# Rows of an expert stage that are served ahead of its loop, put elsewhere; loads and stores of the sync queue put elsewhere

### What does this kernel compute?

```
def decoder_layer(x, ...):
    h = rmsnorm(x, norm_mix);  q, k, v, z, xbc, dt = split(h @ w_in)
    o = rmsnorm(differential_attention(q, k, v), subln) * (1 - lam0)
    y = rmsnorm(ssd_scan(silu(causal_conv(xbc)), dt, ...) * silu(z), ssm_norm)
    x = x + concat(o, y) @ w_out                       # stage "out", 16 tiles of w_out
    x = x + cross_attention(rmsnorm(x, norm_x), mem_k, mem_v) @ wo_x      # stage "wo"
    t = rmsnorm(x, norm_ffn)
    q = (t @ peer_wq); s = q . keys                    # stage "peer", 8 heads, 128 keys twice
    eid, g = the 16 best of 128 x 128 experts per head, softmax of their scores
    act = gelu(einsum('td,thkd->thk', t, u_tab[eid]))
    return x + einsum('thk,thkd->td', g * act, v_tab[eid])
```

### What does the change do?

Nineteen rows more are served ahead of the loop, so 315 instead of 334 stay in it. They are not all new places of the same kind:

- preparation of the second group: 5 rows (none before)
- out: 27 rows instead of 32, one after chunk 13 and none after chunks 14 and 15
- after the norm ahead of cross attention and after the one ahead of the peer heads: 3 rows each (none before)
- wo: 13 rows instead of 16
- gate stage: 4 rows instead of 3 after each of the eight later heads, and 14 instead of 6 after the last gates

The second half of the gates begins after up tile 25 instead of 22 and ends at the same tile 36, and the first half is spread over 21 tiles instead of 18. Ahead of the load of up tile 39 go two down loads instead of four; the other two go behind the first load of gates. In the sync queue of the second group the loads of memory keys, memory values and peer keys, which stood together at out tile 8, stand at tiles 6, 10 and 13, and the stores of `ssm_p` and `conv_p`, which stood at out tile 5, stand at peer tiles 1 and 4.

```diff
--- before.py
+++ after.py
@@ -985,7 +985,7 @@
                 act.wait_ge(s_rowc, 2)
                 act.dma_start(rows_d, turned8[0:2 * SG * TS, :]).then_inc(s_rowd, 16)
 
-        def prepare_dve(dve, o, gi):
+        def prepare_dve(dve, o, gi, rows=0):
             r, cols, n0 = slice(0, SH), COLS[gi], 6 * gi
             dve.wait_ge(s_omix, AH * gi + AH)
             stored(dve, gi, AH)
@@ -1015,9 +1015,12 @@
                 m = dve.tensor_scalar(dtw[r, c], acs[r, c], -1.0, acs[r, (b + 1) * P - 1:(b + 1) * P],
                                       ALU.mult, ALU.add)
                 o.last(m) if b < NB - 1 else m.then_inc(s_dtn, 1)
+            rows_dve(dve, o, rows)
             for j in range(4):
                 been_read(dve, gi, "bc", 0, j)
                 convolve(o, dve, gi, NP_ + j, bc[:, j, :])
+                if j < 3:
+                    rows_dve(dve, o, rows)
             dve.wait_ge(s_dtT, gi + 1)
             dve.tensor_copy(cols2[:, :, :, :].rearrange("p a b c -> p (a b c)"), ptr[:, 0:2 * NB * SH]).then_inc(s_dtn, 1)
 
@@ -1975,11 +1979,12 @@
 
 
         ROWS = 4 * P + 2 * XT
-        R_ATT, R_SSD, R_CROSS, R_WO = (1, 1, 1, 1, 2, 1), (1, 1, 2, 1), 4, 16
-        R_OUT = (2,) * DC
-        R_SEL, R_GATE, R_LAST = 3, 1, 6
-        OUT_END = AH * sum(R_ATT) + NP_ * sum(R_SSD) + sum(R_OUT)
-        HEADS_END = OUT_END + XH * R_CROSS + R_WO + PH // 2
+        R_ATT, R_PREP, R_SSD = (1, 1, 1, 1, 2, 1), 1, (1, 1, 2, 1)
+        R_NORM, R_CROSS, R_WO = 3, 4, 13
+        R_OUT = (2,) * 13 + (1, 0, 0)
+        R_SEL, R_GATE, R_LAST = 4, 1, 14
+        OUT_END = AH * sum(R_ATT) + 5 * R_PREP + NP_ * sum(R_SSD) + sum(R_OUT)
+        HEADS_END = OUT_END + R_NORM + XH * R_CROSS + R_WO + R_NORM + PH // 2
         BEFORE = HEADS_END + PH * R_SEL + (NQ - NQ_HALF) // 2 * R_GATE + R_LAST
         assert OUT_END - sum(R_OUT) < P <= OUT_END and BEFORE < 2 * P
         row_at = [0]
@@ -2516,12 +2521,14 @@
             sp.dma_start(far[3, 0:XT], gate[1][0:XT, :]).then_inc(s_spill, 16)
             for j in range(2, EARLY):
                 if j == EARLY - 1:
-                    for n in range(4):
-                        down_load(sp, n)
+                    down_load(sp, 0)
+                    down_load(sp, 1)
                 up_load(sp, j)
                 if j == EG:
                     extra_choices(sp)
             gate_load(sp, 0)
+            down_load(sp, 2)
+            down_load(sp, 3)
             gate_load(sp, 1)
             later_load(sp)
             up_load(sp, EARLY)
@@ -2539,15 +2546,15 @@
                 sp.wait_ge(s_ev, EN * (EN - 1) + 4 * (k + 1))
                 sp.dma_start(a["y_d"][:, 4 * k:4 * (k + 1), :], xb[:, 4 * k:4 * (k + 1), :]).then_inc(s_out, 16)
 
-        FLAT = {2: 0, 22: 1}
-        LAST_GATES = EARLY - 4
+        FLAT_B, LAST_GATES = 25, EARLY - 4
+        FLAT = {2: 0, FLAT_B: 1}
 
         def chunks(j):
 
             def upto(k):
-                if k < 22:
-                    return NQ_HALF * min(max(k - 3, 0), 18) // 18
-                return NQ_HALF + (NQ - NQ_HALF) * min(k - 22, LAST_GATES - 22) // (LAST_GATES - 22)
+                if k < FLAT_B:
+                    return NQ_HALF * min(max(k - 3, 0), FLAT_B - 4) // (FLAT_B - 4)
+                return NQ_HALF + (NQ - NQ_HALF) * min(k - FLAT_B, LAST_GATES - FLAT_B) // (LAST_GATES - FLAT_B)
             return range(upto(j - 1), upto(j))
 
         LATE = 2
@@ -2687,16 +2694,19 @@
                         load_far(sp, g)
                     if t == first + 3 * g + 6:
                         store_kv(sp, 1, g)
-                if t == TILE[1, "out", 5, 0]:
-                    sp.wait_ge(s_ymix, 2 * NP_)
-                    sp.dma_start(a["ssm_p"].rearrange("s p t -> p s t"), hsave[:, :, :]).then_inc(s_hout, 16)
-                    sp.dma_start(a["conv_p"], tail[:, :, :]).then_inc(s_hout, 16)
-                if t == TILE[1, "out", 8, 0]:
+                if t == TILE[1, "out", 6, 0]:
                     sp.wait_ge(s_mixed_all, 2 * NP_ + 1)
                     sp.wait_ge(s_xout, 48 * XH)
                     sp.dma_start(kall[:, :, :], a["mk_out"].rearrange("c p t -> p c t")).then_inc(s_mem_b, 16)
+                if t == TILE[1, "out", 10, 0]:
                     sp.dma_start(vall[:, :, :], mv_d.rearrange("c p t -> p c t")).then_inc(s_mem_b, 16)
+                if t == TILE[1, "out", 13, 0]:
                     sp.dma_start(pks[:, :, :], a["keys"]).then_inc(s_keys, 16)
+                if t == TILE[1, "peer", 1, 0]:
+                    sp.wait_ge(s_ymix, 2 * NP_)
+                    sp.dma_start(a["ssm_p"].rearrange("s p t -> p s t"), hsave[:, :, :]).then_inc(s_hout, 16)
+                if t == TILE[1, "peer", 4, 0]:
+                    sp.dma_start(a["conv_p"], tail[:, :, :]).then_inc(s_hout, 16)
             experts_sp(sp)
             sp.wait_ge(s_y0, 32)
             sp.wait_ge(s_hout, 32)
@@ -2841,7 +2851,7 @@
                         samples_dve(dve, o)
                         pick8_dve(dve, o, 1)
                         o.renew()
-                prepare_dve(dve, o, gi)
+                prepare_dve(dve, o, gi, R_PREP if gi else 0)
                 o.renew()
                 for i in range(NP_ + 1):
                     pairs_dve(dve, o, gi, i, i < NP_, i > 0, R_SSD)
@@ -2869,6 +2879,8 @@
                     add_square(dve, o, "out", DC - 1)
                 dve.sem_inc(s_sq, 1)
                 norm_dve(dve, o, N_X[gi], X[gi], H[gi], "norm_x", COLS[gi])
+                if gi:
+                    rows_dve(dve, o, R_NORM)
                 o.renew()
                 if gi == 0:
                     cross_dve(dve, o)
```

### What did one profiled run look like?

One profiled execution on the slowest core, in us unless ns is written; L12 is line 12 of the kernel. 1 busy time (PEld: TensorE's weight loads), 2 busy tenths in 40 slices (PEclk: granted clock), 3 DMA queues, 4 the chain that ended last, 5 costly groups with the idle time before them and its releaser, 6 DMA issues.

```text
span 3497.4 us, 40989 instructions
## 1 busy us (share of the span) xinstructions
PE 3238.8 (93%) x15778; PEld 2795.6 (80%) x15778; DVE 2211.0 (63%) x3796; ACT 544.4 (16%) x1301; POOL 768.4 (22%) x688
## 2 busy tenths in 40 slices
PE   8989989999898988669999798999999999999999
PEld 6866668878776767547888687999999999999888
DVE  3234665167885986689786598566666566666664
ACT  2221210202231310211456300000000000000000
POOL 0102210001231323330221123222222222222331
PEclk9999999999998999789999999999999999999999
DMA  4538874436896989774788989999999999999997
GB/s 180 189 111 299 285 291 157 170 131 259 350 400 217 385 341 418 309 315 146 285 328 306 339 311 380 419 419 419 419 418 415 390 418 418 419 416 418 391 392 271
DMA packets 226003, 1131.90 MB, mean 324 GB/s; under 512 B 24850, under 2 KB 68082, under 8 KB 116866
## 3 DMA queue, kind: packets, MB, share of 16 engines
q0 software_dynamic: 93776, 631.45, 45.4%
q1 hardware_dynamic: 98962, 481.57, 35.6%
q10 hardware_dynamic: 33072, 16.27, 1.6%
HBM read 1093.54 MB, written 35.64 MB: 323 GB/s over the span
## 4 chain that ended last, share of the span: by engine, by line
PE 71%; DVE 12%; DMA 10%; issue 3%; ACT 2%; POOL 1%; SPq 1%; POOLq 0%; DVEq 0%; another core or an unknown queue 0%; ACTq 0%
PE pst L2307 22%; PE pj L2339 22%; PE pj L342 20%; DMA gs<-in_peer_u,arena 3%; DVE wide L2255 2%; DVE gs L2243 2%; DMA ring<-in_w 1%; DMA arena<-in_down 1%; DMA out_ssm_s<-arena 1%; DMA gates<-mix 1%; PE pj L1899 1%; DMA xb<-in_cache_v 1%; POOL gs L2293 1%; PE pov L2425 1%; DMA arena<-in_state_ssm 1%
## 5 line engine op out<-in xcount | busy, mean ns | idle before, releaser
L2307 PE MATMUL pst<-hb,ring 128*128 128x248 f32 x4096 | 887.9, 376 | 20.7 <-DMA ring<-in_up 16.9
L2307 PEld LDWEIGHTS pst<-hb,ring 128*128 128x128 f32 x4096 | 783.4, 192 | 101.4 <-DMA ring<-in_up 17.9
L2243 DVE CUSTOM_DVE_ANT_0 gs<-gs,wide 128x2048 f32<-128x2048 f32 x272 | 623.4, 2292 | 252.9 <-DMA gs<-in_peer_u,arena 247.7
L2255 DVE SCALAR_TENSOR_TENSOR wide<-gs,arena,wide 128x2048 f32<-128x2048 f32 x271 | 637.1, 2351 | 220.8 <-DMA gs<-in_peer_v,arena 213.5
L2293 POOL DMA_INDIRECT gs<-in_peer_v,arena x272 | 363.6, 1337 | 1018.0 <-DVE wide L2255 949.8
L2339 PE MATMUL pj<-arena 128*128 128x248 f32 x2560 | 556.2, 377 | 26.5 <-DVE xb L2348 17.4
L2339 PEld LDWEIGHTS pj<-arena 128*128 128x128 f32 x2560 | 492.3, 193 | 80.9 <-issue 18.8
L2293 POOL DMA_INDIRECT gs<-in_peer_u,arena x272 | 323.5, 1189 | 990.9 <-DVE arena L2243 812.2
L342 PE MATMUL pj<-hb,ring 128*128 128x256 f32 x2048 | 475.9, 387 | 4.4 <-DVE hb L276 3.2
L342 PEld LDWEIGHTS pj<-hb,ring 128*128 128x128 f32 x2048 | 391.0, 194 | 65.7 <-issue 10.6
L342 PE MATMUL pj<-gs,ring 128*128 128x264 f32 x1792 | 426.3, 392 | 1.7 <-DVE gs L276 1.7
(11 more groups left out here) (399 smaller groups left out, 2211.5 us busy)
## 6 DMA issues: line engine op xcount, KB each, us to landing
ring<-in_w SPq DMA_DIRECT2D x160, 1024.0 KB, 6.8
ring<-in_up SPq DMA_DIRECT2D x128, 1024.0 KB, 10.3
arena<-in_down SPq DMA_DIRECT2D x256, 512.0 KB, 11.2
mix<-gates SPq DMA_DIRECT2D x16, 992.0 KB, 15.3
gates<-mix ACTq DMA_DIRECT2D x15, 1024.0 KB, 8.3
xb<-in_cache_k POOLq DMA_DIRECT2D x16, 512.0 KB, 6.5
wide<-in_cache_k POOLq DMA_DIRECT2D x16, 512.0 KB, 5.8
xb<-in_cache_v POOLq DMA_DIRECT2D x16, 512.0 KB, 10.5
```

The lines of the kernel that those rows point to most:

```text
L2243: dve.tensor_tensor_reduce(out=row(s), in0=row(s), in1=hnat[:, :], scale=1.0, scalar=0.0, op0=ALU.mult, op1=ALU.add, accum_out=adot[:, n:n ...
L2255: dve.scalar_tensor_tensor(out=acc[:, :], in0=row(s), scalar=wexp[:, n:n + 1], in1=acc[:, :], op0=ALU.mult, op1=ALU.add).then_inc(s_used, 1)
L2307: m = pe.matmul(pst[:, j % 2, 0:TD], ring[:, j % 2, c * P:(c + 1) * P], hb[:, c, XT:TA], start=(c == 0), stop=(c == DC - 1))
```

### How fast was the old version?

| | |
|---|---|
| time, median of 3 runs | 3499.18 us (3496.47 to 3504.97) |
| the profiled execution, its own time | 3499.05 us |
| its span, granted clock of TensorE | 3497.4 us, 0.962 |
| TensorE busy | 3238.8 us, 93% |
| VectorE busy | 2211.0 us, 63% |
| rows in the profile: dot products (L2243), scaled sums (L2255) | 272 x 2292 ns, 271 x 2351 ns |
| data moved | 1131.90 MB, mean 324 GB/s |

### Faster or slower?

Run time stayed within half a per cent, down by 0.25%.

| | before | after |
|---|---|---|
| median | 3498.27 us (20 runs, 3493.6 to 3504.97) | 3490.02 us (20 runs, 3476.12 to 3500.99) |
| ratio | | 0.9975, 95% interval 0.9966 to 0.9983 |
| span of the profiled execution | 3497.4 us | 3488.7 us |
| rows served in the loop | 334 | 315 |

The account below looks back on a forecast made before the run. It took full DMA engines to bound out, VectorE's rows wo, and TensorE and DMA, both nearly full, the loop. Gains 11 + 9 + 4 - 6 + 9 = 27 us gave 3472 us, with 3448 to 3495 us likely.

Parts of the forecast that it names:

- Out: Stage out: five rows of 1.05 MB and a store of about 0.5 MB fewer, 14 us at 415 GB/s, booked as 11 gained.
- Wo: Stage wo: VectorE's rows, one every 3.29 us, pace TensorE; three fewer give 9 to 10 us, 9 in the sum.
- The five rows in the preparation: Preparation: five rows moved there cost nearly nothing, as VectorE is busy 6.70 of 25 us and DMA runs at 139 GB/s.
- Those after the norm ahead of cross attention: Rows after the norms: they fall where 169 GB/s are moved and VectorE has room; no separate term in the sum.
- Gate stage: Eight more rows cost VectorE 19 us, the second half starts about as much later; TensorE waits less, 4 us gained.
- The last rows: Behind the last gates: eight more rows need 19 us of VectorE, 20 of DMA; the loop starts 6 us later.
- The loop: Loop: 19 rows fewer relieve the DMA engines by 5%; TensorE gains only its gaps, 9 us in all.
- The slower case: Last rows and denser gates delay the loop 35 us, out gives 5, the loop nothing: about 3515 us; slower had chance 0.08.

Follow-up runs that it names:

- run 5996: Not a run label: by 1300 us TensorE had run 5996 matmuls in the kernel before and 5998 in the kernel after.

### Why was the prediction wrong: right side, three times too large?

Three terms first: a row is one gather of about 1.05 MB by GpSimd with the dot product or scaled sum that VectorE makes of it; out and wo are the stages that multiply by the output weights ahead of cross attention and behind it; the gate stage is the first 40 up tiles with the gates between them, in two halves, ahead of the loop. The forecast was a gain of 27 us (3472 us), measured was one of 8 us (3498.3 to 3490.0, ratio 0.9975, 0.9966 to 0.9983). The main cause of the small gain: the stages ahead of the experts and the loop gave about what was forecast (22 us for 20, 8.5 for 9), but the gate stage and the passage into the loop, booked as a loss of 2 us together, lost 22 us. The front part of the change alone, without anything in the gate stage or behind it, took 3471.7 us, ratio 0.9926 (0.9911 to 0.9940): the rest of the change makes it about 17 us slower, though it takes 16 rows more out of the loop.

- **Out, booked 11 us.** The reason was that gathers, weight tiles and five other transfers fill the DMA engines, so fewer bytes end the stage sooner. The stage ended 14.5 us sooner by the traces of before and after, and 13.5 to 19.2 us sooner over all six traces with this front part. It stayed bound as it was: 415 GB/s, and the chain of waits still ends in a dot product that waits 12 us for its gather. With the front part alone and the five transfers at their old places, out still ended 9.8 us sooner than in the kernel before; that kernel's total (ratio 0.9945, 0.9932 to 0.9959) can't be told from that with the new places (0.9926, 0.9911 to 0.9940).
- **Wo, booked 9 us.** The rows pace the stage at 3.29 us each, and three fewer were served there. From the end of out to the first up tile the lead grew from 14.5 to 21.9 us, so by 7.5 (6.0 to 9.1 over the six traces). The five rows in the preparation were said to cost nearly nothing, and that held: by 1300 us TensorE had run 5996 matmuls before and 5998 after. Those after the norm ahead of cross attention cost little: the first matmul of wo came at 1478.51 us instead of 1492.40, so 13.9 of the 14.5 us were still there. Out and wo together are 22 us where 20 were booked.
- **Gate stage, booked as 4 us gained: the step that failed.** The eight rows among the heads cost VectorE 19 us and the second half of the gates starts three up tiles later, about as long; from that it was concluded that TensorE would only gain. It did not follow what the delay does to the second half: its end stayed at tile 36, so 34 groups of gate products were packed between eleven up tiles instead of fourteen. Before, six tiles of fourteen had a third group; after, ten of eleven have three and the last has four. A group is four gate products, and there are two PSUM buffers for the groups, so each beyond the second waits for ScalarE to empty one. ScalarE mostly makes the mask of a later group first (1.8 us): such a third group costs 2.66 us where a second costs 0.89. Where VectorE makes that mask, ScalarE copies at once and the third group costs 1.5. Of the first kind there were four before and ten after, of the second two in both, and six more of the first make 6 x 1.77 = 10.6 us. First up tile to last gates took 353.4 us instead of 339.7. The run that isolates it is the front part with only this later start added (and the first half spread over the three tiles more), no rows in it: 350.6 us for that stretch and 3488.8 us in all, ratio 0.9974 (0.9965 to 0.9983), 17 us more than the front alone. The wait at the turn of the halves did shrink, from 7.3 us to 3.1, but waits for up loads grew from 5 to 11 us in the first half, and they did so without the added rows too (10.5 us). The Trainium skill ("Perfetto Trace Analysis", section "Matmuls") says that independent groups should rotate through different PSUM banks so that emptying one overlaps the next group; the trace agrees, since two groups in different buffers cost 0.89 us each and a third, back in the first buffer, 2.66.
- **The last rows, booked as 6 us lost.** They lost 8.1: the time from the last store of gates to the loop's first matmul grew from 37.2 to 45.2 us. VectorE had room for them, as was argued; the DMA engines did not. The store of the last gates is 512 KB and stands in the way of everything behind it, and it shares the engines with the gathers: 28.6 to 31.1 us in the five kernels with six last rows, 33.7, 38.4 and 46.8 in the three with fourteen. With six rows instead of fourteen in the whole change the store took 28.6 us, the passage 36.3, and the kernel 3481.4, ratio 0.9956 (0.9942 to 0.9970) against 0.9975 (0.9966 to 0.9983). The step had the sign right and was 2 us too small. The Trainium skill ("DMA: Bandwidth & Descriptors", section "Issuing engines are not separate DMA queues") says that transfers of the sync, scalar and GpSimd queues run on the same engines and interleave; the trace agrees, since a store of another queue took 17 us longer with 8.3 MB more of gathers under way.
- **The down loads.** The prediction gave their split no term. Putting all four ahead of up tile 39 again gave ratio 0.9973 (0.9963 to 0.9982), no difference from 0.9975.
- **The loop, booked 9 us.** From its first matmul to the end it took 1485.6 us instead of 1494.1: 8.5 us. From 2260 to 3200 us TensorE is busy all the time in both kernels; what was gained lies behind that, where the loads had kept TensorE waiting. The relief of the DMA engines was sized too high: 19 of 334 rows are 5.7% of the rows, but the rate from 2260 to 3200 us fell only from 415 to 404 GB/s, 2.7%, as the loop loads weights too. With 331, 323 and 315 rows in the loop it took 1489.4 to 1491.3, 1484.6 to 1484.9 and 1481.1 to 1485.6 us, so the last eight rows taken out cannot be told from nothing.

The sum by the traces is 21.9 - 13.7 - 8.1 + 8.5 = 8.6 us; the two spans differ by 8.7, the rest is rounding. The slower case, 3515 us, does not follow from its own terms: 35 us lost, with 5 from out, 9 from wo and nothing from the loop gained, make 3520 (3516 if the 4 of the gate stage are kept). What stays open: the losses of the gate stage and of the last rows are not additive. The later second half alone cost 17 us, as much as everything behind the front part together. With the gate stage as before and fourteen last rows the stage was 12 us shorter, but the store behind it took 46.8 us (one of 1024 KB, issued 2.5 us before it on the same queue, was under way with it and took 43.9; in the whole change it took 6.2), and the total (ratio 0.9960, 0.9946 to 0.9974) is not clear of that of the whole change. A ScalarE that copies before it makes the next mask was not run, nor a third PSUM buffer, so that the third groups' price is read from the traces and not from a kernel without it. Eight rows among the heads alone, without the later second half, were not run; the whole change took 2.8 us longer in the gate stage than the later second half without them.

### What carries over to other kernels?

When work is inserted ahead of a point and the end of what follows is kept, count what has to fit between: a producer that fits two of its products between two tiles of its host for nearly nothing can pay three times as much for the third, and an average busy share does not show it. Before filling an engine's idle time, look at what that idle time waits for; here VectorE waited for a small store on full DMA engines, and its new work added transfers to the same engines. A kernel change of several parts should be run by parts: the first part here took 3471.7 us alone, and the whole 3490.0.

### What did the runs show that was not expected?

- A 512 KB store took 28.6 to 46.8 us to land with the engines at 357 to 404 GB/s: 29.3 to 29.7 us with 4 gathers of 1 MB issued beside it, 28.6 and 31.1 with 6, 33.7 and 38.4 with 11, 46.8 with 12. The number of gathers is not all of it; with 4 and with 12 a store of 1024 KB was also under way on its queue.
- GpSimd's gather instructions got longer with fewer rows in the loop: with 315 rows instead of 334 GpSimd was busy for 375 us of the stretch from 2260 to 3200 us instead of 212, with 219 instructions instead of 229; in the two kernels with 323 rows it was busy for 291 and 312 us. One issued by itself took 0.94 us; of several issued back to back the first took 3.00, those between 2.15 and the last 0.94. TensorE was busy all of that stretch in both, so it cost nothing.
